# Delta rule of a two-layer hybrid backbone: the attention matrix formed turned from decays of the other sign, and the outputs added one step later

### What does this kernel compute?

```
E[i,j]  = exp(gc[i] - gc[j])  where j <= i, else 0       # gc: running sum of the log decays g
L       = beta[i] * E * (k k^T)      where j < i          # strictly lower
T       = (I + L)^-1
U       = T (beta v);    W = T (beta exp(gc) k)
un      = U - W S
At      = E * (q k^T)
out     = (q exp(gc)) S + At un
S       = exp(gc[last]) S + (k exp(gc[last] - gc))^T un
```

### What does the change do?

- QK is formed as k q^T instead of q k^T, so the attention matrix comes out turned. It needs the turned decays ET. A VectorE operation forms their exponents from the same E, times -1 and cut with the other direction's mask; ScalarE takes the exponential. The 16 matmuls a step that turned At are gone, and ScalarE copies At to AtT, for both directions at once, from SBUF instead of PSUM.
- LT is copied out of PSUM by ScalarE instead of VectorE, and T and TT are released apart: the first XP waits for T and LT, the first TXT for TT.
- The additions of a step's outputs into `o_sum` move from the end of the step to behind level 0 of the next one; the wait for them moves from the start of the levels to the product UP, which uses the same bank. The last step keeps its own additions at its end.
- GpSimd's kd waits for the outputs' products instead of for their addition.
- One more step is written out: the loop covers steps 3 to 8.

```diff
--- before.py
+++ after.py
@@ -1464,16 +1464,16 @@
     sc = st.sb("sc", [P, 2, 7, 4])
     glz = st.sb("glz", [P, 2, 4])
     free = g.hT[:].rearrange("p k n -> p (k n)")
-    DG, E, kT, qT, L, At, LT, AtT, T, TT, X, tmp, vb, kbe, kd, qd, U, wT, qdT = (
-        free[:, i * 8 * C:(i + 1) * 8 * C].rearrange("p (d h n) -> p d h n", d=2, h=4) for i in range(19))
+    DG, E, kT, qT, L, At, LT, AtT, T, TT, X, tmp, vb, kbe, kd, qd, U, wT, qdT, ET = (
+        free[:, i * 8 * C:(i + 1) * 8 * C].rearrange("p (d h n) -> p d h n", d=2, h=4) for i in range(20))
     S = st.sb("S", [P, 4, C])
     Sg = st.sb("Sg", [P, 4, C])
     un = st.sb("un", [P, 4, C])
 
-    names = ("gathered scaled dg_ready gj_ready e_in e_ready kq_turned kq_ready gram_ready "
-             "l_ready at_ready lt_turned t_next x_prod x_ready tt_prod t_ready").split()
-    (gathered, scaled, dg_ready, gj_ready, e_in, e_ready, kq_turned, kq_ready, gram_ready,
-     l_ready, at_ready, lt_turned, t_next, x_prod, x_ready, tt_prod, t_ready) = ([st.sem(f"{n}{d}") for d in D2] for n in names)
+    names = ("gathered scaled dg_ready gj_ready e_in e_ready et_ready kq_turned kq_ready gram_ready "
+             "l_ready at_ready lt_turned lt_ready t_first t_next x_prod x_ready tt_prod t_ready").split()
+    (gathered, scaled, dg_ready, gj_ready, e_in, e_ready, et_ready, kq_turned, kq_ready, gram_ready,
+     l_ready, at_ready, lt_turned, lt_ready, t_first, t_next, x_prod, x_ready, tt_prod, t_ready) = ([st.sem(f"{n}{d}") for d in D2] for n in names)
 
     names = ("att_turned att_ready qd_turned qdt_ready u_prod u_ready w_prod w_ready kd_ready glz_ready s_reset "
              "ws_prod un_ready s_ready o_prod o_taken waits_met vec_step").split()
@@ -1491,8 +1491,9 @@
         prepare(0, tiles_of(0))
         body(0, 1, tiles_of(1))
         body(1, 2, tiles_of(2))
-        with eng.Fori(0, NTL - 1) as i:
-            body(i + 2, i + 3, (i + 1, NTL - 2 - i))
+        body(2, 3, tiles_of(3))
+        with eng.Fori(0, NTL - 2) as i:
+            body(i + 3, i + 4, (i + 2, NTL - 3 - i))
         body(STEPS - 1, None, None)
 
     def slot(b, half):
@@ -1578,7 +1579,7 @@
                 wait_step(e_in[d], s + 1)
                 wait_step(kq_ready[d], s + 1)
                 unit(d, GRAM, of(kT), of(kT))
-                unit(d, QK, of(qT), of(kT)).then_inc(gram_ready[d], 1)
+                unit(d, QK, of(kT), of(qT)).then_inc(gram_ready[d], 1)
 
             def turn_l(s):
                 for d in D2:
@@ -1586,23 +1587,24 @@
                     unit(d, LTP, of(L), eye).then_inc(lt_turned[d], 1)
 
             def levels(s):
-                if not (isinstance(s, int) and s == 0):
-                    wait_step(o_taken, s)
-                for d in D2:
-                    wait_step(at_ready[d], s + 1)
-                    mm = by_z(d, ATT, of(At), eye)
-                mm.then_inc(att_turned, 1)
                 for lv in range(LEVELS):
                     for d in D2:
-                        wait_step(t_next[d], s * LEVELS + lv + 1)
+                        if lv == 0:
+                            wait_step(t_first[d], s + 1)
+                            wait_step(lt_ready[d], s + 1)
+                        else:
+                            wait_step(t_next[d], s * LEVELS + lv + 1)
                         unit(d, XP, of(LT), of(T)).then_inc(x_prod[d], 1)
                     if lv == 0:
+                        wait_step(s_ready, 2 * s + 1)
                         for d in D2:
                             wait_step(scaled[d], s + 1)
                             mm = by_z(d, QD, of(qd), eye)
                         mm.then_inc(qd_turned, 1)
                     for d in D2:
                         wait_step(x_ready[d], s * LEVELS + lv + 1)
+                        if lv == 0:
+                            wait_step(t_next[d], s * LEVELS + 1)
                         mm = unit(d, TXT, of(X), of(TT))
                         if lv < LEVELS - 1:
                             mm = unit(d, TX, of(TT), of(X))
@@ -1612,6 +1614,8 @@
                     mw = by_z(d, WP, of(kbe), of(TT))
                     if d == 1:
                         mw.then_inc(w_prod, 1)
+                    if d == 0 and not (isinstance(s, int) and s == 0):
+                        wait_step(o_taken, s)
                     mu = by_z(d, UP, of(TT), of(vb))
                 mu.then_inc(u_prod, 1)
 
@@ -1639,7 +1643,7 @@
                     for c in range(2):
                         col = z * FW + h * C
                         nc.tensor.matmul(ps[RS[c], OP, col:col + C], qdT[RS[c], z, h, :], S[RS[c], h, :], start=True, stop=False)
-                        mm = nc.tensor.matmul(ps[RS[c], OP, col:col + C], AtT[RS[c], z, h, :], un[RS[c], h, :], start=False, stop=True)
+                        mm = nc.tensor.matmul(ps[RS[c], OP, col:col + C], AtT[RS[c], z ^ c, h, :], un[RS[c], h, :], start=False, stop=True)
                 mm.then_inc(o_prod, 1)
 
             def prepare(s, tiles):
@@ -1679,7 +1683,7 @@
                     nc.gpsimd.tensor_tensor(kbe[:, d], k, per_head(sc, d, 5), ALU.mult).then_inc(scaled[d], 1)
 
             def body(s, nxt, tiles):
-                wait(pool, o_taken, s)
+                wait(pool, o_prod, 2 * s)
                 for d in D2:
                     k = x3[:, d, FW:2 * FW].rearrange("p (h n) -> p h n", h=4)
                     kk = nc.gpsimd.tensor_tensor(kd[:, d], k, per_head(sc, d, 4), ALU.mult)
@@ -1709,14 +1713,21 @@
                 for d in D2:
                     act.wait_ge(e_in[d], s + 1)
                     nc.scalar.activation(E[:, d], E[:, d], ACT.Exp).then_inc(e_ready[d], 1)
+                for d in D2:
+                    nc.scalar.activation(ET[:, d], ET[:, d], ACT.Exp).then_inc(et_ready[d], 1)
+                for d in D2:
+                    act.wait_ge(lt_turned[d], s + 1)
+                    nc.scalar.copy(LT[:, d], at(d, LTP)).then_inc(lt_ready[d], 1)
 
             def prepare(s, tiles):
                 gather(s, tiles)
                 take(s)
 
             def body(s, nxt, tiles):
-                act.wait_ge(att_turned, s + 1)
-                nc.scalar.copy(AtT[:], bank(ATT)).then_inc(att_ready, 1)
+                for d in D2:
+                    act.wait_ge(at_ready[d], s + 1)
+                wait(act, o_prod, 2 * s)
+                nc.scalar.copy(AtT[:], At[:]).then_inc(att_ready, 1)
                 if nxt is not None:
                     gather(nxt, tiles)
                 act.wait_ge(qd_turned, s + 1)
@@ -1748,6 +1759,7 @@
                         o = V.tensor_tensor(E[:, d], at(d, GJ), per_head(sc, d, 2), ALU.add)
                     link(o)
                     for d in D2:
+                        V.scalar_tensor_tensor(out=ET[:, d], in0=E[:, d], scalar=-1.0, in1=mask(M["gd_allow"][:, 1 - d]), op0=ALU.mult, op1=ALU.min)
                         V.tensor_tensor(E[:, d], E[:, d], mask(M["gd_allow"][:, d]), ALU.min).then_inc(e_in[d], 1)
 
                 def weights():
@@ -1762,7 +1774,9 @@
                 def lower(d):
                     dve.wait_ge(gram_ready[d], s + 1)
                     V.tensor_tensor(L[:, d], tmp[:, d], at(d, GRAM), ALU.mult).then_inc(l_ready[d], 1)
-                    V.tensor_tensor(At[:, d], E[:, d], at(d, QK), ALU.mult).then_inc(at_ready[d], 1)
+                    dve.wait_ge(et_ready[d], s + 1)
+                    wait(dve, att_ready, s)
+                    V.tensor_tensor(At[:, d], ET[:, d], at(d, QK), ALU.mult).then_inc(at_ready[d], 1)
 
                 def inverses():
 
@@ -1772,11 +1786,9 @@
                         o = V.tensor_tensor(T[:, d], L[:, d], mask(M["gd_lvl"][:, 0, d]), ALU.mult)
                     link(o)
                     for d in D2:
-                        dve.wait_ge(lt_turned[d], s + 1)
-                        o = V.tensor_copy(LT[:, d], at(d, LTP))
-                    link(o)
+                        V.tensor_tensor(T[:, d], mask(M["gd_eye"][:]), T[:, d], ALU.subtract).then_inc(t_first[d], 1)
                     for d in D2:
-                        V.tensor_tensor(T[:, d], mask(M["gd_eye"][:]), T[:, d], ALU.subtract)
+                        dve.wait_ge(lt_ready[d], s + 1)
                         o = V.tensor_tensor(TT[:, d], LT[:, d], mask(M["gd_lvl"][:, 1, d]), ALU.mult)
                     link(o)
                     for d in D2:
@@ -1784,14 +1796,17 @@
 
                 return decays, exponents, weights, lower, inverses
 
-            def levels(s):
-
+            def levels(s, own):
+
+                if isinstance(s, int):
+                    before = tiles_of(s - 1) if s else None
+                else:
+                    before = (own[0] - 1, own[1] + 1)
                 for lv in range(LEVELS):
                     for d in D2:
                         dve.wait_ge(x_prod[d], s * LEVELS + lv + 1)
                         V.tensor_tensor(X[:, d], at(d, XP), mask(M["gd_lvl"][:, lv + 2, d]), ALU.mult).then_inc(x_ready[d], 1)
```

(8 more changed lines are left out.)

### What does the profiler show before the change?

The page is one execution under the profiler, slowest core; times in us unless marked ns, Lnnn a source line. Parts: engine busy times, 40 slices in busy tenths (PEclk is TensorE's granted clock), DMA queues, the critical chain, the costliest instruction groups (busy, mean ns, idle before and its releaser), DMA issues. The chain is left out here.

```text
span 4481.4 us, 76150 instructions
## 1 busy us (share of the span) xinstructions
PE 4010.6 (89%) x29996; PEld 2427.4 (54%) x29997; DVE 1769.1 (39%) x3807; ACT 765.4 (17%) x1622; POOL 515.8 (12%) x587
## 2 busy tenths in 40 slices
PE   5989998978889899999988998999887798999997
PEld 2444666657774444444433456666677643444443
DVE  3341516356766511111134324154666563111114
ACT  2100404121111111111112003041211121111111
POOL 0000000011103321111021000000111133111102
PEclk8999999989989999999988999999899999999998
DMA  8106100140003426875555011010100123767746
GB/s 315 61 5 253 39 1 17 32 189 4 4 3 132 158 76 229 312 285 204 206 212 204 0 32 39 1 30 19 39 4 4 50 94 131 272 252 280 289 165 253
DMA packets 168410, 548.17 MB, mean 122 GB/s; under 512 B 43584, under 2 KB 74712, under 8 KB 136314
## 3 DMA queue, kind: packets, MB, share of 16 engines
q1 hardware_dynamic: 119738, 376.01, 23.2%
q0 software_dynamic: 27936, 93.38, 5.8%
q10 hardware_dynamic: 20448, 74.46, 4.1%
HBM read 442.92 MB, written 100.87 MB: 121 GB/s over the span
## 5 line engine op out<-in xcount | busy, mean ns | idle before, releaser
L2444 PE MATMUL ps<-wgu_ex,hT 128*128 x1696 | 755.9, 599 | 11.7 <-issue 9.0
L2444 PEld LDWEIGHTS ps<-wgu_ex,hT 128*128 128x128 f32 x1696 | 318.5, 193 | 374.3 <-issue 374.3
L1553 PE MATMUL ps<-hT 64*64 64x64 f32 x10240 | 382.3, 228 | 51.1 <-DVE hT L1806 20.7
L1553 PEld LDWEIGHTS ps<-hT 64*64 64x64 f32 x10240 | 354.5, 143 | 73.3 <-issue 63.9
L2424 PE MATMUL ps<-wd_ex,hidT_moe 128*128 x848 | 381.7, 593 | 2.1 <-DVE hidT_moe L2518 2.1
L2512 DVE TENSOR_TENSOR hid_moe<-sg_moe,ps 128x256 f32<-128x256 f32 x106 | 44.6, 421 | 702.6 <-ACT sg_moe L2482 702.6
L1966 PE MATMUL ps<-w_out_gm,mixed 128*128 128x512 f32 x576 | 253.7, 599 | 1.8 <-ACT mixed L2039 1.8
L2424 PEld LDWEIGHTS ps<-wd_ex,hidT_moe 128*128 128x128 f32 x848 | 153.2, 190 | 155.5 <-issue 155.5
L1240 PE MATMUL ps<-hT,w_gd 128*128 128x512 f32 (+1 forms) x576 | 215.1, 535 | 10.2 <-DMA w_gd<-in_w_in 10.2
L451 PE MATMUL ps<-hT,w_hy 128*128 128x512 f32 (+1 forms) x480 | 198.0, 575 | 0.7 <-DMA w_hy<-in_w_in 0.7
L2504 DVE COPY y_moe<-ps 128x512 f32<-128x512 f32 x106 | 73.3, 692 | 302.5 <-PE ps L2424 302.5
(11 more groups left out here) (406 smaller groups left out, 5734.7 us busy)
## 6 DMA issues: line engine op xcount, KB each, us to landing
wgu_ex<-in_moe_gate SPq DMA_DIRECT2D x64, 1024.0 KB, 7.9
wgu_ex<-in_moe_up SPq DMA_DIRECT2D x64, 1024.0 KB, 10.6
wd_ex<-in_moe_down SPq DMA_DIRECT2D x64, 1024.0 KB, 12.5
y_dram<-y_moe ACTq DMA_DIRECT2D x106, 512.0 KB, 8.7
w_front<-in_w_ada SPq DMA_DIRECT2D x12, 2048.0 KB, 17.4
ada_wa<-in_w_ada SPq DMA_DIRECT2D x12, 2048.0 KB, 8.8
y_dram<-zero_gd SPq DMA_DIRECT2D x32, 512.0 KB, 15.0
x_dram<-x_mix ACTq DMA_DIRECT2D x18, 512.0 KB, 2.6
```

Source lines behind the costliest of these rows:

```text
L1553: mm = nc.tensor.matmul(ps[RS[c], 2 * d + place[0], col:col + C], lhs(d, h, c), rhs(d, h, c), start=True, stop=True)
L2444: mm = nc.tensor.matmul(g.ps[:, 2 + q, :], xT[:, q, k, :], wgu[:, bass.ds(place, 1), :, k, :].rearrange("p o i n -> p (o i) n"), start=k = ...
```

### How fast was the old version?

| | us |
|---|---|
| median of 3 runs | 4481.58 |
| lowest, highest | 4468.58, 4486.73 |
| the profiled execution, device time | 4483.5 |
| its span in the trace | 4481.4 |

### What was predicted before the run?

Delta-rule steps were taken as bound by alternating short VectorE operations and waiting TensorE matmuls. 8 us gained at written-out boundaries and 8 us lost in loops left nothing; 3 us for clock gave 4478 us, range 4450 to 4504.

### What happened to the run time?

About level: a run takes 0.23% more time than it did.

| | before, us | changed, us |
|---|---|---|
| median of 12 runs each | 4479.59 | 4488.82 |
| lowest, highest | 4468.58, 4486.73 | 4475.59, 4497.15 |
| span of the profiled execution | 4481.4 | 4495.3 |

The changed kernel takes 1.0023 times as long, 95% interval 1.0013 to 1.0032: about 9 us more, 0.2%.

A forecast was written before the change was run, and what follows sets the result against it.

The forecast's parts named there:

- a better clock: Whole kernel: the smaller matmul count may save a little clock, so the forecast went 3 us below the time before.
- the loss at a looped boundary: At each of some thirteen boundaries in loops: 0.6 us lost, 8 us in all.
- the turning: At a loop boundary: only the turning of At goes, 1.3 us gained.
- the turned decays: Ahead of the state's correction: two operations forming ET add 1.4 us, mostly hidden by 0.92 us of waiting; 0.5 us lost.
- Written-out boundaries: Some five written-out step boundaries: first product of the levels 3.5 us earlier, 1.6 us net gained each, 8 us in all.
- the 3.7 us pause in front of the turning: At a loop boundary, TensorE idle from 1154.6 to 1158.33: looks like the loop's own and should stay.
- The additions behind level 0: Where VectorE meets level 1 with at most 0.33 us idle: four moved additions lose about 1.4 us in every step.
- strongest case for slower: First matmuls after a pause run slower, now paid by the levels' products: 1.5 us more a step, 4510 us.

### Why was the prediction wrong?

**The main cause.** The kernel got 0.2% slower because TensorE refetches its instructions whenever the loop over the steps branches back, and the change took away the work that had covered this. In the changed kernel TensorE stood still for 3.2 to 3.7 us at such a boundary and then, after 14 matmuls in layer 1 and 8 in layer 2, for 1.8 to 2.5 us more, with no semaphore left to wait for. The kernel before fetched its nine blocks a step as well, and its first pause was as long, 3.2 to 3.7 us. But VectorE was still at work then: in layer 1 its first product of the levels started 5.9 to 6.3 us after the state's update in the loop, and 5.9 us in the written-out steps, so that pause cost it next to nothing. With TensorE's loop in the changed kernel merely moved by 40 instructions in layer 1 and 48 in layer 2, both pauses vanished, the instruction fetches of a step fell from nine to none, a looped step fell from 40.9 to 33.7 us, and the kernel from 4488.8 to 4420.2 us. With the additions alone moved back to the end of their step, where VectorE does them while TensorE stands still anyway, the kernel took 4469.1 us, 0.2% less than the kernel before. With every step written out the change was worth 55 us (4486.7 without it, 4431.4 with it). The loop had hidden all of it.

**The direction.** The forecast was 3 us faster: 8 us gained where steps are written out, 8 us lost in the loop, and 3 us guessed for a better clock. Measured were 9 us slower. Gains in written-out steps and losses in the loop is what was found, but the two didn't cancel: 15.8 us were gained and 28.7 us lost in the traces. The forecast had also counted some five boundaries without a branch back and thirteen with one; the changed kernel has eight and ten. With these counts its own terms give about 7 us faster. The step that failed is the loss at a looped boundary, put at 0.6 us (1.3 gained by the turning, 1.4 lost by the additions, 0.5 lost by the turned decays), which measured 2.9 us. What follows is each term.

**Written-out boundaries: near in number, in part by luck.** Said was 3.5 us off the path to the first product, less 1.4 us for the moved additions and 0.5 us for the turned decays, 1.6 us a step. The first product came 3.5 us earlier (2.5 us behind the state's update in place of 5.9) and VectorE's first operation of level 0 3.1 us earlier, and the four steps written out in both kernels became 1.8 us shorter. But the other terms came out otherwise. From level 0 to level 1 these steps lost 0.3 us and not 1.4: the kernel before spent 3.4 to 4.7 us of that stretch at the lower clock in each of them, the changed kernel 3.4 us in one of them and none in the other three. Behind level 1 they lost 1.0 us and not 0.5. With every step of both kernels written out, steps without a pause differed by 2.9 us.

**The loop's boundary, the turning: half of what was claimed.** The prediction took the 3.7 us pause in front of the turning for the loop's own and kept it, which was right: with the additions put back at the end of the step it was there too, 3.1 to 3.6 us. From that it claimed the 1.3 us of the turning as gained. But there is a second pause. The kernel before had it in layer 2 at each looped boundary (1.8 to 2.3 us, behind 7 matmuls). In layer 1 it had it now and then, behind 42 matmuls and for up to 0.8 us, and that is where the forecast had looked. In the changed kernel it falls behind 14 matmuls in layer 1, inside the first product. So in layer 1 the levels began 7.8 us after the state's update both before and after, nothing gained. In layer 2 it was 9.3 us before and 7.9 after. The mean gain is 0.7 us and not 1.3: 0.6 us of the miss.

**The additions behind level 0: the largest miss.** Forecast were 1.4 us from level 0 to level 1. In the loop that stretch grew from 4.9 to 7.6 us, 2.7 us more. Putting only the additions back took 1.8 us off it. The other 0.9 us go with matmuls at the lower clock, which the forecast had named only as its strongest case for slower and left out of its sum. On the mean of the ten looped steps, 1.8 us of the stretch lay at the lower clock in the kernel before, 3.9 us with the additions put back, and 4.5 us in the changed kernel. Three looped steps of the kernel before that had at most 0.2 us of it there took 4.2 to 4.3 us for the stretch. The stretches of one loop boundary in the changed kernel show it (columns as in any table of windows: busy times by engine, then the granted clock):

```profile
1148.88:1153.29 4.41, 0.89 (x31) 0.78 (x26) 3.88 (x9) 1.36 (x3) 1.36 (x2) 1.00 0.02 4
...
1156.21:1160.20 3.99, 3.99 (x72) 3.99 (x74) 1.23 (x6) 1.46 (x3) 0.00 (x0) 0.50 0.02 4
```

and the same boundary in the kernel before, from the turning of At on:

```profile
1158.33:1161.90 3.57, 2.74 (x53) 2.55 (x55) 1.47 (x5) 0.59 (x1) 0.00 (x0) 0.58 0.02 5
1161.90:1166.00 4.10, 4.10 (x87) 4.10 (x84) 1.23 (x6) 2.19 (x5) 0.00 (x0) 0.53 0.02 4
```

After two pauses the clock is at 0.50 of 2.4 GHz, that is 1.2 GHz, for 4.0 us in which TensorE is busy throughout: the turning of qd takes 1.94 us there and 1.13 us in a loop without pauses. The kernel before had slow time here too, but the turning of At ran through part of it while VectorE was still building TT. The Trainium skill, "TensorE: Matmul & The Clock Gate", in its part on the clock gate, says that an idle array falls to half rate and regains full rate under sustained work. The trace agrees at this boundary: the clock is at 1.00 over the stretch with the first pause, at 0.50 behind it, and at 1.00 again from 1165 to 1186 us, with TensorE busy for 19.0 of 21.0 us.

**The turned decays: right.** Forecast were 0.5 us in front of the state's correction. From the start of the next step's preparation to that correction the kernel before took 5.4 us in the loop and the changed one 5.9 to 6.1. The rest of a looped step behind level 1 grew by 0.9 us in all, the other 0.4 us of it in three of the ten steps, in which the granted clock dropped to 0.66 over level 1 and the step took 42 us in place of 40 to 41.

**What the branch does.** The Trainium skill, "Runtime: NRT & Kernel Launch", section "Instruction fetch mechanics", says that instructions arrive in blocks of 16 KiB (256 instructions), that TensorE holds 128 KiB, and that a taken branch to a block outside the two that are held stalls the engine for a DMA. The runs here agree on the blocks: over five looped steps of the changed kernel 45 packets made 0.74 MB, 16 KB each, and adding 24 instructions ahead of the loop moved the second pause by exactly 12 pairs of weight load and matmul, 24 instructions. They agree on the stall, 3.2 to 3.7 us. The same section says of the two blocks that they are all that is held, and that fetching is purely sequential. For TensorE the measurement decides otherwise: a loop with 836 matmuls and as many weight loads a step, over six blocks of 256, ran through five steps without a single fetch.

**The rival explanations.** That the pauses of written-out code make up the 55 us fell with their sums, 22 us without the change and 20 us with it. That the loss is the added work of VectorE, in every step alike, fell with the written-out kernels: the change is worth 55 us there with all that work in it. That the pauses are a dependence between engines fell with the inserted waits, which changed no dependence. What remains open: whether the kernel before could be placed as well; its loop is 62 instructions longer (it has 32 matmuls and their weight loads more), and that wasn't tried. Its looped steps took 38.0 us and its pause-free written-out ones 36.7 us, so placement might give it some 16 us at twelve boundaries, an estimate. So of the 69 us between the changed kernel and the well placed one (61 us by their ratios to the kernel before, 1.0023 and 0.9887), part may belong to placement and not to the change.

### What carries over to other kernels?

A pause that ends in "issue" at a loop's boundary is instruction fetching until shown otherwise: compare a looped step with a written-out one, and look for instruction packets in the same window. Work that ends before such a pause does is free, so shortening it or moving it elsewhere gains nothing and can lose. First get rid of the fetches behind the branch, by writing steps out or by moving the loop's head with a few satisfied waits (a shorter body wasn't tried), and then judge other changes.

### What did the runs show of the hardware that was not expected?

- A loop of 1,731 instructions on TensorE ran with no instruction fetch at all, or fetched nine blocks a step, depending on where its head lay. A move by 24 instructions left layer 1 with both pauses, a move by 40 freed it; a move by 48 freed layer 2.
- 96 waits came out as 48 instructions more in the program. Many of them are dear: with 140 and 164 such instructions ahead of the loop, TensorE reached the first product 16.0 and 18.5 us after the state's update, in place of 2.5.
- Straight code pauses as well. In the kernel before, written out, most steps had one pause of 1.3 to 2.1 us without a wait, and the kernel was 9 us slower than with its loop. That these pauses are instruction fetching too isn't shown.
